# The last megabyte of a weight stream, loaded as sixteen transfers of eight partitions

## The chip, the core and the metric

The kernel runs on one core of one Trainium2 chip. The metric is the device time of one execution in microseconds: the median of three runs is 1696.63 (1695.11 to 1699.48). The trace is of one further execution under the hardware profiler, with a time of its own.

## The reference

One layer of a diffusion trunk over 256 latent tokens and 256 context tokens, with D = 2048, in float32. What is computed, cut to what matters:

```
u      = modulate(rms_norm(x), ...)            # c @ w_mod gives six vectors
mix    = [neighbourhood attention | two-way retention](u @ w_in) @ w_out
h      = x + gate * mix
u2     = modulate(rms_norm(h), ...)
# expert choice: each of 16 experts takes its 32 best tokens
xe     = u2[idx]                                # (16, 32, 2048)
hid    = silu(xe @ w_gate[e]) * (xe @ w_up[e])  # 2048 x 1024 each
ye     = (hid @ w_down[e]) * gates              # 1024 x 2048
out    = rms_norm(h + gate2 * scatter_add(ye))
```

Each expert has 24 MiB of weights (three matrices of 8 MiB), 384 MiB for the sixteen.

## The kernel before

The first 740 us compute the modulation vectors, the projections, attention and retention. The rest, the expert stage, goes through the 16 experts in order, each with 32 tokens. Its weights stream from HBM into a ring of six buffers of 2 MiB (`ring`, `ring_b`, `ring_c`), used in turn. An expert has twelve items of 2 MiB: four of w_gate, four of w_up, four of w_down. SP (SyncE) issues every item as one DMA of 128 partitions and 16 KiB a partition, once TensorE has counted up `moe_used` for the item that lay in the buffer before (lines 513 to 524, helper `expert_item`). Nothing else is on SP's queue in this stage.

TensorE takes an item as soon as its semaphore `ring_full` has the full count: 32 matmuls for gate and up items, whose columns are then summed (lines 931 and 956), and for a w_down item matmuls of the 32 hidden columns (line 885). VectorE weights the product (`yy`, line 1632), TensorE scatters it over the 256 tokens with a one-hot matmul (`combine`, line 868, four matmuls of 2 x 2 parts for each of four column blocks) and VectorE adds it to `h` (line 1640).

The last expert is different in its down part. Its weights are stored a second time as `w_down_last`, eight pieces j = 0 to 7 of 1 MiB, 128 rows of 8 KiB (2,048 float32) each: j = 0 to 3 hold the left 1,024 columns of the result, j = 4 to 7 the right ones. `last_down_item` (line 489) issues them in pairs into the two halves of a buffer, each half with its own semaphore. `down_columns` (lines 891 to 907) waits for each piece, does its eight matmuls (line 901), and combines the two left column blocks behind j = 5 and j = 6, and the two right ones at the end, behind j = 7. Then come the tail: VectorE and GpSimd finish the norm (lines 1709 to 1717, 1793, 1795), ScalarE does a part (line 1245), and SP stores the output in four transfers (line 535).

Semaphores of transfers count to 16 for each transfer, so the wait for a piece is for 16 above what was there before (`fills[s] + 16` at line 896 for the odd pieces).

The load of `mrow` at line 1140 is named by the prediction, too. It stands in ScalarE's queue long before the expert stage, and is the one load of few partitions: `mrow[0:P:32, m, :]` from `b_row[m]`, four rows of 512 float32, for m = 0 and 1.

Of the kernel before, what the change touches and what calls it, by code (L numbers as in the profile page):

```python
# [13 lines left out]
P = 128  # L14
# [36 lines left out]
CHUNKS = KC  # L51
MIX_FROM = 11
SPLIT, SPARE, EARLY = 3, 7, 9
NA_BLOCKS = {3: 0, 6: 1}
RET_BLOCKS = {9: 0, 13: 1}

# [17 lines left out]
def place(b, k):  # L74

    return 2 * k + b if b < PAIRED else CHUNKS * b + k
# [103 lines left out]
def build(nc, x, x_cols, cond, w_mod_a, w_mod_b, b_row, w_in, rpb, w_out,  # L180
# [115 lines left out]
    def sem(name):  # L296
        return es.enter_context(nc.semaphore(name))
# [9 lines left out]
    ring_full = [sem(f"ring_full{i}") for i in range(12)]  # L307
# [46 lines left out]
    slot, fill, fills, free_at = [], [], [0] * 12, [-99] * 12  # L354
# [62 lines left out]
    RING = len(moe_pairs)  # L417

    def slot_buf(s):
        return ring[:, s, :] if s < 8 else (ring_b if s < 10 else ring_c)[:, s % 2, :]  # L420

    def ring_place(i):

        return i - (i > SPLIT) - (i > SPARE) - (i > EARLY)
# [19 lines left out]
    def pair_buf(d):  # L444
        both = ring[:, 2 * d:2 * d + 2, :] if d < 4 else (ring_b if d == 4 else ring_c)[:, :, :]
        return both.rearrange("p s c -> p (s c)")
# [11 lines left out]
    @block.sync  # L458
    def _(sp):
        for j in range(4):  # L460
            sp.dma_start(xnT[:, 4 * j:4 * j + 4, :].rearrange("p k t -> p (k t)"), x_cols[j]).then_inc(tok_in[j], 16)
        for n, (kind, b, q) in enumerate(items):
            if fill[n] > 16:

                k0, b0, q0 = items[max(i for i in range(n) if slot[i] == slot[n])]
                if k0 == "mod" and b0 < MOD_BEFORE:
                    sp.wait_ge(mod_item_used, 4 * b0 + q0 + 1)
                elif k0 == "mod":
                    sp.wait_ge(mod_mac, KC * (b0 - MOD_BEFORE) + 2 * q0 + 2)
                else:  # L470
                    sp.wait_ge(lo_split, place(b0, 4 * q0 + 3) + 1)
            if kind == "mod" and b < MOD_BEFORE:
                src = w_mod_a[b, q]
            elif kind == "mod":
                src = w_mod_b[b - MOD_BEFORE, q]
            else:
                src = w_in[b, q] if b < NB else w_out[b - NB, q]
            sp.dma_start(slot_buf(slot[n]), src).then_inc(ring_full[slot[n]], 16)

        def expert_item(e, i, at_):  # L480

            d = moe_pairs[at_ % RING]
            src = (w_gate, w_up, w_down)[i // 4][bass.ds(e, 1), i % 4]
            sp.dma_start(pair_buf(d), src.rearrange("a p n -> (a p) n")).then_inc(ring_full[2 * d], 16)

        def last_down_item(j):

            s = 2 * moe_pairs[(5 + j // 2) % RING] + j % 2
            sp.dma_start(slot_buf(s), w_down_last[j]).then_inc(ring_full[s], 16)


        sp.wait_ge(chunk_used, CHUNKS * NB)
        sp.dma_start(early[:, :], w_down[0, EARLY - 8]).then_inc(early_full, 16)
        sp.wait_ge(ret_out, 8)
        sp.wait_ge(ret_gated, 2)
        ring_items = [i for i in range(16) if i not in (SPLIT, SPARE, EARLY)]
        for i in ring_items[:RING]:
            d = moe_pairs[ring_place(i)]
            if d < 2:
                for s in (2 * d, 2 * d + 1):  # L500
                    _, b0, q0 = items[max(n for n in range(n_items) if slot[n] == s)]
                    sp.wait_ge(lo_split, place(b0, 4 * q0 + 3) + 1)
            if d == 4:
                sp.wait_ge(chunk_used, CHUNKS * (NB + NO))
                for s in range(2):
                    sp.dma_start(halves[s][:, :], w_gate[0, SPLIT][:, 2048 * s:2048 * s + 2048]).then_inc(half_full[s], 16)
            if d == 5:
                sp.wait_ge(r_pe, 1)
            expert_item(0, i, ring_place(i))
        sp.wait_ge(h_sq, 2 * NO)  # L510
        sp.wait_ge(r_pe, 1)
        sp.dma_start(spare[:, :], w_up[0, SPARE - 4]).then_inc(spare_full, 16)
        for n in ring_items[RING:]:
            sp.wait_ge(moe_used, ring_items[ring_place(n) - RING] + 1)
            expert_item(n // 12, n % 12, ring_place(n))
        with sp.Fori(0, E - 2) as e:
            for n in range(16, 28):
                sp.wait_ge(moe_used, e * 12 + (n - RING + 1))
                if n in (20, 24):
                    sp.sem_inc(down_begun, 1)  # L520
                expert_item(e + n // 12, n % 12, n - 3)
        for i in range(4, 8):
            sp.wait_ge(moe_used, 12 * (E - 1) + i - RING + 1)
            expert_item(E - 1, i, i - 3)
        for j in range(8):
            if j % 2 == 0:
                sp.wait_ge(moe_used, 12 * (E - 1) + 8 + j // 2 - RING + 1)
            last_down_item(j)
        for i, (t, half) in enumerate(((1, 0), (0, 0), (1, 1), (0, 1))):
            cs = slice(1024 * half, 1024 * half + 1024)  # L530
            if i == 1:
                sp.wait_ge(f_out_a, 1)
            else:
                sp.wait_ge(f_out, max(i, 1))
            sp.dma_start(out_v[t][:, cs], h2n[:, t, cs]).then_inc(out_done, 16)
        sp.wait_ge(out_done, 64)
# [3 lines left out]
    def _(pe):  # L540
# [65 lines left out]
        def turn_tile(b, i):  # L606

            m, t = n_kq[b] + i, turn_order(b)[i]
            wait_evacuated(pe, b, t)
            if BLOCKS[b][0][1] == "r" and t < 2:  # L610
                pe.wait_ge(roped, n_rope[b] + t + 1)
            if m >= 2:
                wait_turned_read(pe, m - 2)
            pe.wait_ge(mod_add, sums_by(b + 1, 4 + i))
            for hh in range(4):
                last = nc.tensor.transpose(bank[6 + m % 2][:, P * hh:P * hh + P], tmp[:, stage_of(b, t), P * hh:P * hh + P], ident)
            last.then_inc(kq_turned, 1)
# [153 lines left out]
        for b in range(PAIRED, NB + NO):  # L771
            for k in range(KC):
# [7 lines left out]
                if (b, k) in MOD_SUMS:  # L780
                    n_mixed = 4 * sum(1 for nb in NA_BLOCKS if nb < b or (nb, KC - 1) == (b, k))
                    if n_mixed:
# [4 lines left out]
                if prev in kq_blocks and 4 <= k < 4 + tiles_of(prev):  # L787
                    turn_tile(prev, k - 4)
                if b in NA_BLOCKS:
                    g = NA_BLOCKS[b]  # L790
                    if 4 <= k < 12:
# [5 lines left out]
                if b in RET_BLOCKS:  # L797
                    g = RET_BLOCKS[b]
# [64 lines left out]
        def combine(g, ei, cb):  # L863

            pe.wait_ge(y_ok, g * 16 + (4 * ei + cb + 2))
            pe.wait_ge(comb_add, g * 32 + (8 * ei + max(2 * cb - 2, 1)))
            for t in range(2):
                mm((bank[cb] if t else bank[6 + cb % 2])[:, :], gcur[:, P * t:P * t + P], yy[:, cb, :],  # L868
                   start=True, stop=True).then_inc(comb, 1)
# [21 lines left out]
        def down_columns(g, ei):  # L891

            for j in range(8):
                half, r = j // 4, j % 4
                s = 2 * moe_pairs[(5 + j // 2) % RING] + j % 2
                pe.wait_ge(ring_full[s], 16 * 8 * g + fills[s] + 16 * (2 * ei + (5 + j // 2) // RING + 1) if j % 2 == 0 else fills[s] + 16)
                w = slot_buf(s).rearrange("p (k c) -> p k c", k=2)
                for n in range(2):
                    for kk in range(2):
                        quad = 2 * ((r + n) % 2) + kk  # L900
                        last = mm(bank[2 * half + n][32 * quad:32 * quad + 32, :], hT[:, 2 * r + kk, :],  # L901
                                  w[:, kk, 512 * n:512 * n + 512], start=r < 2, stop=r >= 2)
                last.then_inc(moe_used, 1)
                if j in (5, 6):
                    combine(g, ei, j - 5)
            combine(g, ei, 2)
            combine(g, ei, 3)
# [69 lines left out]
    def _(act):  # L977
# [70 lines left out]
        def query_tile(b, t):  # L1048
            act.wait_ge(kq_turned, n_kq[b] + t + 1)
            src = bank[6 + (n_kq[b] + t) % 2][:, :].rearrange("p (h n) -> p h n", h=4)  # L1050
            a(qT[:, :, P * t:P * t + P], src, ACT.Copy, scale=SCALE).then_inc(kq_act, 1)
# [93 lines left out]
        for b in range(PAIRED, NB + NO):  # L1145
            prev = b - 1
            for k in range(KC):
# [18 lines left out]
                if prev in kq_blocks and BLOCKS[prev][0][0] == "q" and 4 <= k < 6:  # L1166
                    query_tile(prev, k - 4)
                if b in NA_BLOCKS:
                    g = NA_BLOCKS[b]
                    if 4 <= k < 12:  # L1170
# [78 lines left out]
    def _(dve):  # L1249
# [265 lines left out]
        for b in range(PAIRED, NB + NO):  # L1515
            prev = b - 1
            for k in range(KC):
                if k == 0 and 0 <= prev < NB:
                    evacuate(prev)
                if prev in RET_BLOCKS and k == 9:  # L1520
                    ret_mixed(RET_BLOCKS[prev], 0)
                    ret_mixed(RET_BLOCKS[prev], 1)
                if b in NA_BLOCKS:
                    g = NA_BLOCKS[b]
# [332 lines left out]
```

## Time and profile before

| | |
|---|---|
| median of 3 runs | 1696.63 us (1695.11 to 1699.48) |
| profiled execution, its own time | 1697.75 us |
| span of the profile | 1696.0 us |
| PE busy | 1435.1 us, 85% |
| PEld | 847.9 us, 50% |
| DVE | 714.7 us, 42% |
| ACT | 335.3 us, 20% |
| POOL | 105.5 us, 6% |
| HBM read | 589.69 MB, mean of the DMA traffic 350 GB/s |

PE is TensorE's matmuls, PEld its weight loads, DVE VectorE, ACT ScalarE, POOL GpSimd, SP SyncE; SPq is SP's issuing of a DMA. Times are in us from the start of the span, L901 is line 901 of the kernel. The span leaves out what lies around the first and the last instruction, 1.75 us of the profiled execution. A chain of waits follows the work that ended last backwards, at each step to what released it. "DMA to landing" is the time from the issue of a transfer to its last completion.

### The profile page before, as it was taken

The page shows a single profiled execution, that of the slowest core. Times are in us where ns is not written, and L with a number is a line of the kernel's source. Part 1 is how long each engine was busy: PE and PEld are TensorE (multiplying, and loading weights), DVE is VectorE, ACT ScalarE, POOL GpSimd, SP SyncE. Part 2 cuts the span into 40 slices and gives each one's busy share as a digit, 9 for nine tenths or more (in the row PEclk, how much of TensorE's full clock was granted, in tenths as well). Part 3 has the DMA queues.
Part 4 walks back from the last instruction along what each step waited for, and adds up shares of the span by engine and source line. Part 5 has one row for each costly group of instructions (what it writes and reads, how often), then busy time and mean ns, then how long its engine had stood idle before and what let it go on. Part 6 is the DMA issues. An engine that isn't in the chain of part 4 may idle for free. (4 is left out here: it accounts for less than half of the span.)

```text
span 1696.0 us, 19468 instructions
## 1 busy us (share of the span) xinstructions
PE 1435.1 (85%) x7868; PEld 847.9 (50%) x7868; DVE 714.7 (42%) x1167; ACT 335.3 (20%) x582; POOL 105.5 (6%) x83
## 2 busy tenths in 40 slices
PE   8999999999999999979877777767787676877675
PEld 6678788878888777754313242321432122332212
DVE  4446777678768777561222122202221120422023
ACT  3333333243333345531000000000000000000001
POOL 0000000013312240000000000000000000000001
PEclk7999999999999999988878798778878897987878
DMA  9996658657646755699999999999999999999995
GB/s 397 420 421 224 225 199 302 227 216 255 241 173 237 286 197 199 213 407 371 413 428 426 430 427 427 429 426 428 427 429 426 428 429 426 428 428 427 429 427 238
DMA packets 55107, 593.02 MB, mean 350 GB/s; under 512 B 6248, under 2 KB 6376, under 8 KB 7152
## 3 DMA queue, kind: packets, MB, share of 16 engines
q1 hardware_dynamic: 53712, 585.13, 84.7%
q10 hardware_dynamic: 1312, 6.68, 1.0%
q8 instruction: 64, 1.05, 0.2%
q14 instruction: 19, 0.16, 0.0%
HBM read 589.69 MB, written 2.10 MB: 349 GB/s over the span
## 5 line engine op out<-in xcount | busy, mean ns | idle before, releaser
L931 PE MATMUL bank<-ring,xg 128*32 128x512 f32 x1264 | 191.3, 739 | 113.3 <-DMA ring<-in_w_up 76.5
L1338 DVE TENSOR_TENSOR whl<-ring,whl 128x512 fp32r<-128x512 f32 x276 | 207.7, 756 | 135.1 <-ACT whl L1016 133.9
L1016 ACT ACTIVATE whl<-ring 128x512 fp32r<-128x512 f32 x276 | 173.5, 630 | 267.1 <-PE bank L600 213.3
L598 PE MATMUL bank<-whl,uh 128*128 128x512 f32 x512 | 206.6, 403 | 1.7 <-DVE vv L1367 0.7
L600 PE MATMUL bank<-whl,ul 128*128 128x512 f32 x512 | 199.8, 390 | 0.0
L599 PE MATMUL bank<-whl,uh 128*128 128x512 f32 x512 | 199.6, 390 | 0.0
L1684 DVE COPY gup<-bank 128x512 f32<-128x512 f32 x32 | 22.1, 692 | 389.4 <-PE bank L931 389.4
L931 PEld LDWEIGHTS bank<-ring,xg 128*32 128x32 f32 x1264 | 38.7, 122 | 251.3 <-DMA ring<-in_w_up 125.1
L1321 DVE SCALAR_TENSOR_TENSOR part<-ring,csT,part 128x1024 f32<-128x1024 f32 x104 | 141.7, 1363 | 0.1
L1231 ACT ACTIVATE gup<-bank 128x512 f32<-128x512 f32 x32 | 18.7, 597 | 604.4 <-PE bank L931 604.4
L885 PE MATMUL bank<-ring,hT 128*32 128x512 f32 x720 | 103.2, 711 | 39.5 <-DMA ring<-in_w_down 38.5
L868 PE MATMUL bank<-yy,gcur 128*128 128x512 f32 x256 | 121.0, 626 | 13.3 <-DVE yy L1632 13.3
L1632 DVE TENSOR_TENSOR yy<-bank,m 128x512 f32<-128x512 f32 x64 | 39.8, 684 | 197.4 <-PE bank L885 191.6
L598 PEld LDWEIGHTS bank<-whl,uh 128*128 128x128 f32 x512 | 96.2, 188 | 25.8 <-issue 2.3
L600 PEld LDWEIGHTS bank<-whl,ul 128*128 128x128 f32 x512 | 96.1, 188 | 20.7
L599 PEld LDWEIGHTS bank<-whl,uh 128*128 128x128 f32 x512 | 96.3, 188 | 19.0 <-issue 0.5
L931 PE MATMUL bank<-ring_b,xg 128*32 128x512 f32 x496 | 70.2, 691 | 31.6 <-DMA ring_b<-in_w_up 31.6
L868 PEld LDWEIGHTS bank<-yy,gcur 128*128 128x128 f32 x256 | 49.6, 200 | 91.3 <-issue 53.4
L594 PE MATMUL bank<-uh,whl 128*128 128x512 f32 (+1 forms) x256 | 90.7, 354 | 0.7 <-DVE kT L1349 0.4
L595 PE MATMUL bank<-uh,whl 128*128 128x512 f32 (+1 forms) x256 | 86.3, 337 | 0.0
L596 PE MATMUL bank<-ul,whl 128*128 128x512 f32 (+1 forms) x256 | 86.1, 336 | 0.0
L885 PEld LDWEIGHTS bank<-ring,hT 128*32 128x32 f32 x720 | 24.5, 130 | 119.1 <-issue 59.1
(246 smaller groups left out, 1630.6 us busy)
## 6 DMA issues: line engine op xcount, KB each, us to landing
ring<-in_w_up SPq DMA_DIRECT2D x46, 2048.0 KB, 25.6
ring<-in_w_down SPq DMA_DIRECT2D x45, 2048.0 KB, 26.0
ring<-in_w_gate SPq DMA_DIRECT2D x33, 2048.0 KB, 25.1
ring<-in_w_mod_b SPq DMA_DIRECT2D x63, 1024.0 KB, 5.2
ring<-in_w_in SPq DMA_DIRECT2D x53, 1024.0 KB, 5.1
ring_b<-in_w_up SPq DMA_DIRECT2D x16, 2048.0 KB, 22.7
ring_b<-in_w_gate SPq DMA_DIRECT2D x15, 2048.0 KB, 25.8
ring_c<-in_w_gate SPq DMA_DIRECT2D x15, 2048.0 KB, 20.9
```

The lines of the kernel that those rows point to most:

```text
L594: mm(to, wh[:, cols], hi[:, k, 0:n], start=k == 0 and not (shared and t >= 2), stop=False)
L595: mm(to, wl[:, cols], hi[:, k, 0:n], start=False, stop=False)
L596: last = mm(to, wh[:, cols], lo[:, k, 0:n], start=False, stop=k == KC - 1 and not (shared and t < 2))
L598: mm(ps, hi[:, k, cols], wh, start=k == 0, stop=False)
L599: mm(ps, hi[:, k, cols], wl, start=False, stop=False)
L600: last = mm(ps, lo[:, k, cols], wh, start=False, stop=k == KC - 1)
L868: mm((bank[cb] if t else bank[6 + cb % 2])[:, :], gcur[:, P * t:P * t + P], yy[:, cb, :], start=True, stop=True).then_inc(comb, 1)
L885: last = mm(bank[cb][32 * quad:32 * quad + 32, :], hT[:, r, :], w[:, r % 2, 512 * cb:512 * cb + 512], start=r < 4, stop=r >= 4)
L931: last = mm(bank[2 * m + half][32 * kk:32 * kk + 32, :], xg[:, 4 * j + kk, CAP * ei:CAP * ei + CAP], parts[kk // of][0][:, kk % of, 512 * ...
L1016: a(whl[:, cidx % (AHEAD + 1), 0, :], slot_buf(slot[n])[:, 512 * (k % 4):512 * (k % 4) + 512], ACT.Copy).then_inc(hi_split, 1)
L1321: ins = v.scalar_tensor_tensor(out=acc, in0=w, scalar=csT[:, k, 0:1], in1=acc, op0=ALU.mult, op1=ALU.add)
L1338: v.tensor_tensor(whl[:, cidx % (AHEAD + 1), 1, :], slot_buf(slot[n])[:, 512 * (k % 4):512 * (k % 4) + 512], whl[:, cidx % (AHEAD + 1), 0, ...
```

## The change

A new constant gives the number of partitions of one transfer of the last piece. The last of the eight pieces, j = 7, is issued as 16 transfers of 8 partitions (64 KiB) each, from partition 0 upwards, all on the same semaphore; j = 0 to 6 stay one transfer each. The wait for j = 7 is for 16 x 16 above what was there before.

```diff
--- before.py
+++ after.py
@@ -51,6 +51,7 @@
 CHUNKS = KC
 MIX_FROM = 11
 SPLIT, SPARE, EARLY = 3, 7, 9
+LAST_ROWS = 8
 NA_BLOCKS = {3: 0, 6: 1}
 RET_BLOCKS = {9: 0, 13: 1}
 
@@ -486,7 +487,9 @@
         def last_down_item(j):
 
             s = 2 * moe_pairs[(5 + j // 2) % RING] + j % 2
-            sp.dma_start(slot_buf(s), w_down_last[j]).then_inc(ring_full[s], 16)
+            rows = P if j < 7 else LAST_ROWS
+            for p in range(0, P, rows):
+                sp.dma_start(slot_buf(s)[p:p + rows, :], w_down_last[j, p:p + rows, :]).then_inc(ring_full[s], 16)
 
 
         sp.wait_ge(chunk_used, CHUNKS * NB)
@@ -893,7 +896,7 @@
             for j in range(8):
                 half, r = j // 4, j % 4
                 s = 2 * moe_pairs[(5 + j // 2) % RING] + j % 2
-                pe.wait_ge(ring_full[s], 16 * 8 * g + fills[s] + 16 * (2 * ei + (5 + j // 2) // RING + 1) if j % 2 == 0 else fills[s] + 16)
+                pe.wait_ge(ring_full[s], 16 * 8 * g + fills[s] + 16 * (2 * ei + (5 + j // 2) // RING + 1) if j % 2 == 0 else fills[s] + 16 * (1 if j < 7 else P // LAST_ROWS))
                 w = slot_buf(s).rearrange("p (k c) -> p k c", k=2)
                 for n in range(2):
                     for kk in range(2):
```

## Rows read from the trace of the kernel before

**Rows 1.** The page: 40 equal slices, busy tenths of TensorE, of the DMA engines, GB/s

```profile
PE   8999999999999999979877777767787676877675
...
DMA  9996658657646755699999999999999999999995
GB/s 397 420 421 224 225 199 302 227 216 255 241 173 237 286 197 199 213 407 371 413 428 426 430 427 427 429 426 428 427 429 426 428 429 426 428 428 427 429 427 238
```

**Rows 2.** Chain of waits from 1640 us: start, length, what

```profile
1647.50 0.33 SPq L489
...
1647.87 25.42 DMA ring<-in_w_down_last
...
1673.33 1.06 PE bank L901 x8
1674.40 1.91 PE bank L868 x4
1676.31 1.00 PE bank L901 x8
1677.31 1.91 PE bank L868 x4
1679.22 1.04 PE bank L901 x8
...
1689.61 0.66 DVE h2n L1717
```

**Rows 3.** Timeline: start, length, engine, line, operation, count, idle time before and its releaser

```profile
1673.33 1.06 PE L901 MATMUL bank<-ring,hT 128*32 128x512 f32 x8 [1.16 <-DMA ring<-in_w_down_last]
...
1676.24 1.07 PE L901 MATMUL bank<-ring,hT 128*32 128x512 f32 x8
1677.24 1.98 PE L868 MATMUL bank<-yy,gcur 128*128 128x512 f32 x4
...
1679.15 1.06 PE L901 MATMUL bank<-ring,hT 128*32 128x512 f32 x8
```

**Rows 4.** Line 489's issues of j = 6 and j = 7: nanoseconds, start, time to landing

```profile
L489 SPq DMA_DIRECT2D ring<-in_w_down_last x1: 328/328/328, 1652.4 to 1652.4; - x1
DMA to landing us min/median/max: 23.4/23.4/23.4
...
L489 SPq DMA_DIRECT2D ring<-in_w_down_last x1: 434/434/434, 1652.8 to 1652.8; - x1
DMA to landing us min/median/max: 25.4/25.4/25.4
```

**Rows 5.** Stretches: length, busy us of each engine, clock, DMA share, GB/s

```profile
1667.00:1669.00 2.00, 2.00 (x16) 0.62 (x12) 0.00 (x0) 0.00 (x0) 0.00 (x0) 0.50 1.00 418
1669.00:1670.00 1.00, 1.00 (x8) 0.22 (x4) 0.00 (x0) 0.00 (x0) 0.00 (x0) 0.50 0.73 303
1671.00:1672.00 1.00, 1.00 (x12) 0.16 (x8) 0.60 (x1) 0.00 (x0) 0.00 (x0) 1.00 0.49 205
1673.00:1674.00 1.00, 0.67 (x8) 0.16 (x8) 0.00 (x0) 0.00 (x0) 0.00 (x0) 1.00 0.53 221
1675.00:1675.50 0.50, 0.50 (x3) 0.24 (x2) 0.01 (x1) 0.00 (x0) 0.00 (x0) 1.00 0.32 131
1676.00:1677.00 1.00, 1.00 (x9) 0.16 (x8) 0.83 (x2) 0.72 (x2) 0.65 (x1) 1.00 0.08 33
1677.00:1678.00 1.00, 1.00 (x6) 0.49 (x3) 0.04 (x1) 0.72 (x2) 1.00 (x2) 1.00 0.04 16
```

**Rows 6.** DMA packets from 1600 to 1630 us, full transfers only

```profile
DMA packets 882, 12.85 MB, mean 428 GB/s; under 512 B 98, under 2 KB 98, under 8 KB 98
```

**Rows 7.** Line 1140's two loads of four rows, and the packets of ScalarE's queue, q10

```profile
L1140 ACTq DMA_DIRECT2D mrow<-in_b_row x2: 512/804/1096, 129.7 to 130.8; - x2
...
q10 hardware_dynamic: 16, 0.02, 4.0%
```

**Rows 8.** DMA packets from 1671 to 1675 us: count, MB, share of 16 engines

```profile
DMA packets 114, 0.85 MB, mean 213 GB/s; under 512 B 10, under 2 KB 10, under 8 KB 10
...
q1 hardware_dynamic: 114, 0.85, 50.6%
```

**Rows 9.** What SP's queue waited for from 1590 us: us, times, longest

```profile
SPq L535 <- DVE h2n L1717: 36.2, 2, 35.8
```

## The prediction

> **What bounds the kernel now.** I read the page's 40 slices first. From slice 21 on, the 16 DMA engines are busy 90% or more and the kernel takes in 426 to 430 GB/s, while TensorE falls to seven tenths [rows 1]: the expert stage is bound by the weight stream, and only the last slice, with the tail of the kernel, leaves the stream. The chain of waits of the last 50 us says where the stream hands over to compute: the transfer issued at 1647.87 us is followed for 25.42 us, to 1673.29, and from there on everything is compute, without another transfer, to the end [rows 2]. Line 489 issues the eight one-megabyte pieces j = 0 to 7 of the last expert's down weights; the one at 1647.87 is the sixth, j = 5. So the last wait that sets the end is for j = 5. The timeline shows how the next two stand: the matmuls of j = 6 start at 1676.24 and those of j = 7 at 1679.15, each straight behind the four combine matmuls of 1.98 us, with TensorE never idle [rows 3].
>
> The changed transfer is j = 7. Its issue was at 1652.8 and it landed 25.4 us later, at 1678.2; j = 6 was issued at 1652.4 and landed 23.4 us later, at 1675.8 [rows 4]. Against their matmuls, j = 7 has 1679.15 - 1678.2 = 0.95 us of slack and j = 6 has 1676.24 - 1675.8 = 0.4 us. That slack is the first number of the sum.
>
> The table of stretches shows what the 16 engines do then. Up to 1669 they are all busy; from 1671 to 1675 the DMA share is 0.49 to 0.53 at 205 to 221 GB/s, half of 418; then it fades, with 0.04 to 0.08 (about one engine in 16) to nearly 1678 [rows 5]. So eight engines finish their part of the whole stream by about 1670, and the other eight, the late half, run on to 1675 or later, one of them to almost 1678: it is the late half that sets when j = 5, 6 and 7 land. Which engines are late no view says.
>
> **The change, part by part.**
> 1. How many engines one small transfer uses. In a stretch of full transfers the stream has 882 packets, 98 of them under 512 B and 784 whole rows [rows 6]: eight rows to one small completion packet, so a transfer of 128 rows is spread over 16 engines with eight rows each. The nearest row to the new form is the load of four rows into mrow: two of them leave 16 packets on their queue (4 rows and 4 completion packets each) [rows 7], so four rows went over four engines with one row each. I take it that eight rows go over eight engines, one row each.
> 2. What the last megabyte then takes. In 1671 to 1675 there are 114 packets, 104 of them rows of 8 KB, in 50.6% of 16 engines [rows 8]: 0.506 x 16 x 4 / 104 = 0.311 us a row. Before: 8 x 0.311 = 2.49 us on each of 16 engines. After: if the same eight engines get all 16 transfers, 16 x 0.311 = 4.98 us on each of them and nothing on the rest. The bound below is that the eight change from transfer to transfer, or that a row is split: 2.49 us again.
> 3. The 16 issues. A large transfer costs SP 0.33 to 0.43 us [rows 4]; the two four-row ones cost their engine 0.51 and 1.10 us [rows 7]. Fifteen more issues are 15 x 0.33 = 5 us at least and 15 x 1.10 = 16.5 us at most, so the last leaves by 1652.8 + 0.4 + 16.5 = 1669.7. The engines reach the last rows only near the end of the stream, after 1675, and SP then sits 35.8 us until the outputs at 1689 [rows 9]. Both ends cost nothing. If SP took over 1.6 us each, the last issue would come after 1677 and the term would show.
> 4. The wait of line 896 now counts 16 x 16 on a semaphore that TensorE alone reads at that place. It is one wait as before; behind it stand the eight matmuls of j = 7, the combine of the last two column blocks, and with them the whole tail. Each microsecond that j = 7 lands after 1679.1 is one microsecond of the kernel. j = 0 to 6 are issued before it and are untouched, except through contention (rivals).
> 5. Whose engines. If the eight are the late half, its engines reach the last megabyte at about the same time as before, and need 4.98 us in place of 2.49: j = 7 lands at 1678.2 + 2.49 = 1680.7, 0.05 us later its matmuls start, 1680.75 - 1679.15 = +1.6 us. If they are the early half, the 4.98 us start at about 1669.5 - 2.5 = 1667 and end near 1672 to 1675, before they are wanted: 0. The two are about as likely by the rows. I take +1.6, since contention, of which part 6 speaks, moves the second case the same way.
> 6. Rows of eight neighbouring partitions. Before, an engine always had its own eight rows. Now eight engines write into one group of eight partitions at once and move on to the next together. No row of the trace shows this. From below it costs 0 (each engine keeps 0.311 us a row). From above, if such a group takes one row at a time, the megabyte takes 128 x 0.311 = 39.8 us and j = 7 lands near 1673 + 39.8 = 1712.8, +34 us. The rows nearest to it are those of the tail itself, where eight engines keep 0.311 us each; I put it at no more than a small loss in the forecast and give it a rival.
>
> The Trainium skill, "DMA: Bandwidth & Descriptors", section "Why a DMA increments its semaphore by 16 and not by 1", says that the number of engines is the largest up to 16 that divides the slowest dimension, and that on SP's queue these are always the lowest-numbered. Part 1 stands without it. With it the bound of 2.49 us in part 2 would go, and the sum would be 4.98 us for certain.
>
> The sum: +1.6 us. The profiled execution took 1697.75 us (span 1696.0), 1.1 above the median of the three runs, 1696.63. The changed kernel would have a profiled span of about 1697.6 and a median of 1696.63 + 1.6 = **1698.2 us**.
>
> **Rivals.**
> A. The early half gets the megabyte, or the late half is relieved. j = 7 then leaves the late engines and lands early. For it: half of the engines are idle from 1670 on. But j = 5 is issued before j = 7 and its landing at 1673.29 is what releases the chain, so nothing is gained; and from 1670 to 1676 the early engines write into partitions that the late ones are also filling with j = 5 and j = 6, which can cost up to the 2.49 us of work moved ahead of them. 0 to +2.5, 1696.6 to 1699.1.
> B. Crowding, the other side: slower than can be missed. The mechanism: eight engines in step send their rows into one group of eight partitions, which takes them at less than the pace of eight engines; on the late half nothing hides it. At twice 0.311 us a row, 16 rows are 9.95 us, j = 7 lands at 1678.2 + 9.95 - 2.49 = 1685.7, and the kernel ends at +6.6, 1703.2. It passes 5 us from 0.53 us a row on. For it: the eight rows are of one transfer and start together. Against it: the engines run up to a few us apart by then [rows 5], so they do not all meet.
> The Trainium skill, "SBUF — State Buffer", section "Can I just issue two DMAs to hit both halves?", speaks against the change: the write ports are picked by the partition span of one transfer, and only one that spans all 128 hits them all. By its map in the section "Door 1: The DMA port swizzle" eight partitions lie on two ports, four engines to each; at an engine's row time from the rows that would be up to 16 x 4 x 0.311 = 19.9 us. No row here shows it.
> C. It does not do what it says: the eight rows are still spread over 16 engines. 0, 1696.6.
> D. A gain. At most the start of j = 7 could come earlier, but it stands behind the combine that starts at 1677.24 and takes 1.98 us [rows 3], after j = 6, itself behind j = 5. No more than about 1 us, 1695.6, unless j = 5 too lands earlier, for which nothing speaks.
>
> **How the numbers follow.** Less than 0.3%, 5.1 us, can't be told from no change. Forecast 0.40; A 0.20; B 0.27, of which 0.22 pass 5.1 us; C 0.06; D 0.07, of which I leave 0.03 for a gain over 5.1 us that I can't name. Faster 0.03, same 0.75, slower 0.22. The three runs before lie within 1695.1 to 1699.5, so 1695.2 is the low end; the high end takes in B to a little past its price, 1704.5. The forecast's own range is 1696.0 to 1700.0.
>
> **What would show each step.** In the trace of after: SP issues 16 transfers of 64 KB from 1652.8 on, by 0.4 to 1.1 us each (part 3). The share of the DMA engines falls from 1.0 to about 0.5 near 1667 instead of 1669.5 and stays there to about 1678 (late half, forecast), or stays near 1.0 to about 1672 and then falls to 0.5 (early half, A). Small packets: 128 completion packets for the last megabyte are eight engines a transfer, 256 are C. Mean time of a row near 0.31 us is no crowding, 0.5 or more is B. TensorE waits 1.6 us for line 489's transfer before j = 7 (forecast), not at all (A, C), or over 5 us (B). The wait for j = 5 must stay near 1673.3; if it moves by more than the landing of j = 7 does, the prediction's premise that only the last transfer changes is wrong.

## The result, and the profile after

The changed kernel takes 1701.55 us in the median of seven runs (1700.19 to 1704.37), the kernel before 1698.47 in seven runs beside them (1695.11 to 1699.67). The ratio is 1.0026, with a 95% interval of 1.0016 to 1.0035: 4.4 us slower, 2.7 to 5.9. It is not the quotient of the two medians, which lie 3.1 us apart; both figures are inside the interval. That is less than 0.3% and yet not nothing. The profiled execution took 1701.31 us with a span of 1699.5, against 1697.75 and 1696.0: 3.5 us more in the span. The views of this section are of the profiled execution of after.

The page of the kernel after, against [rows 1]: TensorE's slices move by a tenth here and there, the DMA engines' not at all, and in the last slice the stream delivers 213 GB/s instead of 238 at the same "5". Most of that says nothing: the last slice of after starts 3.4 us later, at 1657.0 instead of 1653.6, and 3.4 us of a stream of 418 GB/s are 1.4 MB, more than the 1.1 MB that the slice is short of. What does say something is the "5", as many busy engines for fewer bytes. But a fortieth of the span is too coarse for this change.

```profile
PE   8999999999999999979877877867786767877765
...
DMA  9996658657646755699999999999999999999995
GB/s 398 420 421 220 225 198 304 229 210 260 235 173 246 286 187 206 221 406 371 411 427 427 428 427 429 427 427 428 420 430 427 428 427 429 426 428 428 427 426 213
```

The timeline of after, TensorE at the last three pieces (its matmuls alone: start, length, engine, line, ..., in brackets the idle time before and who ended it), answers to [rows 3]:

```profile
1675.55 1.07 PE L904 MATMUL bank<-ring,hT 128*32 128x512 f32 x8 [2.62 <-DMA ring<-in_w_down_last]
1676.55 1.99 PE L871 MATMUL bank<-yy,gcur 128*128 128x512 f32 x4
1678.50 1.07 PE L904 MATMUL bank<-ring,hT 128*32 128x512 f32 x8
1679.50 1.98 PE L871 MATMUL bank<-yy,gcur 128*128 128x512 f32 x4
1682.65 1.06 PE L904 MATMUL bank<-ring,hT 128*32 128x512 f32 x8 [1.17 <-DMA ring<-in_w_down_last]
```

Read the starts one below the other. j = 5 starts at 1675.55, where it was 1673.33: +2.22. j = 6 follows at 1678.50, +2.26, behind the combine and without a wait of its own. j = 7 starts at 1682.65, where it was 1679.15: +3.50, since TensorE waits another 1.17 us for the small transfers. From there to the end it is 16.85 us in both. So the loss has two terms: some 2.2 us are already there before the piece that was changed is wanted, because j = 5, whose transfer was not touched and was issued earlier, lands later; 1.2 us come with j = 7 itself.

The chain of waits of after (start, length, what), against [rows 2]: it now ends in the last small transfer, and SP's issues stand in it only because the chain must go back somewhere.

```profile
1651.17 2.25 SPq L492
...
1653.47 0.56 SPq L492
...
1660.85 21.76 DMA ring<-in_w_down_last
...
1682.65 1.11 PE bank L904 x8
```

The stretches of after (length, busy us of TensorE, its weight loads, VectorE, ScalarE, GpSimd, then TensorE's granted clock, DMA share, GB/s), against [rows 5]:

```profile
1666.00:1668.00 2.00, 1.55 (x8) 0.40 (x12) 0.39 (x1) 0.00 (x0) 0.00 (x0) 0.50 0.98 410
1668.00:1670.00 2.00, 2.00 (x16) 0.54 (x12) 0.00 (x0) 0.00 (x0) 0.00 (x0) 0.50 1.01 328
1670.00:1672.00 2.00, 2.00 (x24) 0.51 (x20) 0.00 (x0) 0.00 (x0) 0.00 (x0) 0.87 0.96 258
1672.00:1674.00 2.00, 0.93 (x12) 0.02 (x4) 1.29 (x2) 0.00 (x0) 0.00 (x0) 1.00 0.82 193
1674.00:1676.00 2.00, 0.45 (x4) 0.16 (x8) 0.00 (x0) 0.00 (x0) 0.00 (x0) 1.00 0.84 201
...
1680.00:1682.00 2.00, 1.48 (x4) 0.38 (x2) 1.17 (x2) 0.57 (x3) 1.65 (x2) 1.00 0.10 41
```

Set the last two columns side by side. At 1668 to 1670 the engines are all busy and move 328 GB/s where a busy stream moved 418. At 1672 to 1676 they are 82 to 84% busy and move about 200 GB/s, what eight engines moved before at a share of 0.49 to 0.53. Some 13 engines are busy in place of eight, for the same bytes: each row takes longer. The packets of 1672 to 1676 say how much:

```profile
DMA packets 146, 0.79 MB, mean 197 GB/s; under 512 B 50, under 2 KB 50, under 8 KB 50
...
q1 hardware_dynamic: 146, 0.79, 83.3%
```

96 rows of 8 KiB in 0.833 x 16 x 4 us of engine time are 0.555 us a row, against 0.311 [rows 8]. And the end, 1678.5 to 1682:

```profile
DMA packets 41, 0.16 MB, mean 47 GB/s; under 512 B 21, under 2 KB 21, under 8 KB 21
...
q1 hardware_dynamic: 41, 0.16, 11.4%
```

Here 1.8 engines (0.114 x 16) are left and take 0.114 x 16 x 3.5 / 20 = 0.319 us a row: no crowding any more. There is one completion packet to each row, so a small transfer leaves one row and one completion on each of its engines: eight rows, eight engines. And it tells whose they are. A late engine that gets the small transfers has 16 of these rows at the end and is through some 2.5 us after one that has eight; had all eight late ones got them, the share would be 0.5. It is two engines: of the eight that get the last megabyte two are of the late half and six of the early one. e7 below counts them a second way: while its small transfers run, the share is 0.88, 14 engines of 16, which are the late eight and six more.

### The profile page after: what moved, and what is told of

Read it like the earlier page. It is cut to its first block and busy times, and to the rows that moved or that the text cites. A ratio compares the mean times of both kernels' runs of the same rounds, so it can differ in the third digit from the quotient of the medians.

```text
span 1699.5 us, 19483 instructions
## 1 busy us (share of the span) xinstructions
PE 1445.7 (85%) x7868; PEld 853.5 (50%) x7868; DVE 716.1 (42%) x1167; ACT 334.9 (20%) x582; POOL 105.5 (6%) x83
## 5 line engine op out<-in xcount | busy, mean ns | idle before, releaser
L871 PE MATMUL bank<-yy,gcur 128*128 128x512 f32 x256 | 126.0, 648 | 13.3 <-DVE yy L1635 13.3
L959 PEld LDWEIGHTS bank<-small,gup 128*128 128x128 f32 x512 | 77.5, 243 | 9.1 <-ACT gup L1234 9.1
```

## The experiments

All experiments were timed in five rounds beside the kernel before; e8 to e11 have five to seven executions each, the others ten to twelve. "j = 5 after j = 1" is a ruler inside one profile: the landing of j = 5 less the landing of j = 1, each from its issue and its time to landing. j = 1 lands at 1663, before the last megabyte is reached, so the ruler is free of shifts further up. It is 9.9 us before the change and 12.4 after. For j = 1 the view of issues of after reads

```profile
L492 SPq DMA_DIRECT2D ring_c<-in_w_down_last x1: 432/432/432, 1637.4 to 1637.4; - x1
DMA to landing us min/median/max: 25.7/25.7/25.7
```

The diffs are against the changed kernel. Where a diff only adds lines, they stand in place of its loop, behind an `if j < 7:` that issues the other pieces as before. In the last column stands TensorE's idle time that one of these transfers ended; waits under half a microsecond are left out. It is no measure of the loss by itself, since a wait also vanishes when TensorE comes late: in e1 its granted clock was 0.50 from 1666 to 1670 and 0.51 to 1672, and it reached j = 5 after that had landed.

| kernel | ratio, 95% interval | about us | j = 5 after j = 1 | wait in its profile |
|---|---|---|---|---|
| kernel before | 1 | 0 | 9.9 | 1.2 (j = 5) |
| changed kernel | 1.0026, 1.0016 to 1.0035 | +4.4 | 12.4 | 2.6 (j = 5), 1.2 (j = 7) |
| e1, 8 rows only | 0.9998, 0.9989 to 1.0008 | -0.3 | 9.9 | none |
| e3, both sides spread | 1.0013, 1.0005 to 1.0022 | +2.2 | 11.1 | 0.9 (j = 6), 1.3 (j = 7) |
| e4, source spread | 1.0029, 1.0020 to 1.0039 | +4.9 | 13.7 | 2.1 (j = 5) |
| e5, destination spread | 1.0018, 1.0009 to 1.0027 | +3.1 | 12.3 | 1.3 (j = 5) |
| e6, reversed | 1.0024, 1.0015 to 1.0033 | +4.1 | 15.2 | 3.1 (j = 4), 1.3 (j = 5) |
| e2, 16 rows | 1.0019, 1.0010 to 1.0028 | +3.2 | 12.1 | 1.2 (j = 5), 0.7 (j = 6) |
| e7, partitions 0 to 63 | 1.0008, 0.9998 to 1.0017 | +1.4 | 10.2 | none |
| e8, partitions 64 to 127 | 1.0040, 1.0026 to 1.0053 | +6.8 | 14.7 | 3.2 (j = 5) |
| e9, 0 to 63, neighbours | 1.0033, 1.0021 to 1.0045 | +5.6 | 13.1 | 0.8 (j = 4), 2.4 (j = 5) |
| e10, upper half in one | 1.0029, 1.0017 to 1.0041 | +4.9 | 13.7 | 1.6 (j = 4), 2.2 (j = 5) |
| e11, two halves | 1.0030, 1.0019 to 1.0041 | +5.1 | 13.5 | 1.8 (j = 5) |
| e12, cut by columns | 1.0001, 0.9992 to 1.0010 | +0.2 | 10.3 | 0.6 (j = 5) |

The intervals are about a thousandth wide to each side, so neighbours in the table are often not apart; the argument rests on e1, e7 and e12 against the changed kernel, e8, e9 and e11. The upper end of e7's interval just touches the lower end of the changed kernel's.

**e1: how much could be had or lost at all.** Only the first eight rows of the last megabyte are loaded, and the wait is for 16 again.

```diff
-            for p in range(0, P, rows):
-                sp.dma_start(slot_buf(s)[p:p + rows, :], w_down_last[j, p:p + rows, :]).then_inc(ring_full[s], 16)
+            sp.dma_start(slot_buf(s)[0:rows, :], w_down_last[j, 0:rows, :]).then_inc(ring_full[s], 16)
```

> Leaves out 120 of the 128 rows of the last megabyte (one transfer of 8 partitions, and the wait for 16). It is the floor: what the last megabyte can cost or give at all. Theory W (write side: rows of the small transfers crowd in the partitions they are written to) and theory R (read side: they crowd in HBM) both expect j = 5 to land as in the kernel before, about 1673.3, TensorE not to wait for j = 7, and the time of the kernel before, -0.5 to 0 us. Theory Q (the 16 transfers hurt by their number on SP or in the queue, not by their rows) expects the same. If the time falls by 2 us or more, the last megabyte held up j = 5 in the kernel before too, and the premise of the prediction was wrong.

Measured: 1697.2 us, no difference from before. The last megabyte as one transfer costs nothing that a measurement shows, so there was nothing to gain in it, and the +4.4 us are wholly a cost of how it is loaded. Two of its stretches:

```profile
1668.00:1670.00 2.00, 2.00 (x12) 0.39 (x8) 0.00 (x0) 0.00 (x0) 0.00 (x0) 0.50 0.51 213
...
1672.00:1674.00 2.00, 2.00 (x21) 0.48 (x16) 1.03 (x2) 0.00 (x0) 0.00 (x0) 1.00 0.13 53
```

At 1668 to 1670 the late half works alone, at a share of 0.51 and 213 GB/s, and by 1672 it is nearly through with j = 0 to 6. In after the same two microseconds have 16 busy engines and 328 GB/s, not twice 213, and the late half is still at j = 5 in 1675.

**e3, e4, e5: which side of the transfer crowds.** Sixteen transfers of eight rows as in the changed kernel, but the eight rows lie four apart (b + r, b + r + 4, ... within a block of 32), in HBM and in SBUF (e3), in HBM alone (e4) or in SBUF alone (e5). e4 and e5 put rows in other partitions than the reference wants.

```diff
# e3
+            for b in range(0, P, 32):
+                for r in range(4):
+                    sp.dma_start(slot_buf(s)[b + r:b + 32:4, :], w_down_last[j, b + r:b + 32:4, :]).then_inc(ring_full[s], 16)
# e4, in the loop for n in range(16), with b = 32 * (n // 4) + n % 4
+                sp.dma_start(slot_buf(s)[8 * n:8 * n + 8, :], w_down_last[j, b:32 * (n // 4) + 32:4, :]).then_inc(ring_full[s], 16)
# e5, in the same loop
+                sp.dma_start(slot_buf(s)[b:32 * (n // 4) + 32:4, :], w_down_last[j, 8 * n:8 * n + 8, :]).then_inc(ring_full[s], 16)
```

> 16 transfers of eight rows as in the changed kernel, but the eight rows of one lie four partitions apart (b + r, b + r + 4, ... of each 32), in HBM and in SBUF. Theory W expects the mean row from 1672 to 1676 to fall from 0.55 us to under 0.40, j = 5 to be waited for 0 to 1 us longer than in the kernel before (the changed kernel: 2.2 later), and the end at +1 to +2.5 us of the kernel before, since the engines that get the transfers still carry 16 rows of 0.31 us and not 8. Theory R expects the same, for the sources are spread too; the next two runs tell them apart. Theory Q (number of transfers) expects no change from the changed kernel: +3 to +4.5 us, rows of 0.55 us.

> The eight rows of a transfer are read four rows apart in HBM but written to eight neighbouring partitions (the rows of the last megabyte are thereby permuted, which changes the values and not the work). Theory W expects what the changed kernel shows: rows of 0.5 to 0.6 us, j = 5 about 2.2 us late, +3 to +4.5 us. Theory R expects rows under 0.40 us and +1 to +2.5 us. Theory Q: +3 to +4.5.

> The eight rows of a transfer are read from 64 KiB in one piece in HBM but written four partitions apart (rows of the last megabyte permuted, the work the same). Theory W expects rows under 0.40 us, j = 5 no more than 1 us late, +1 to +2.5 us. Theory R expects rows of 0.5 to 0.6 us and +3 to +4.5 us. Theory Q: +3 to +4.5.

Measured: +2.2, +4.9 and +3.1 us. Spreading the source alone changes nothing for the better (e4 stands with the changed kernel), spreading the destination lowers the cost in both kernels that do it. Their intervals touch those of the others, and by the plain medians e3 is 3.2 us above the kernel before, no less than the changed kernel's 3.1, so the times alone are an indication and no more. The two stretches of e4 and e5 in which the small transfers begin, in this order, tell the sides apart:

```profile
1666.00:1668.00 2.00, 1.35 (x8) 0.40 (x12) 0.42 (x1) 0.14 (x1) 0.00 (x0) 0.50 0.91 250
```

```profile
1666.00:1668.00 2.00, 1.85 (x12) 0.54 (x16) 0.09 (x1) 0.00 (x0) 0.00 (x0) 0.50 0.89 365
```

With neighbours as the destination the stream falls to 250 GB/s although the source is spread; with neighbours as the source and a spread destination it moves 365 at the same share, 0.32 us a row. So the rows crowd where they are written and not where they are read. The stretches of e3 showed the rest:

```profile
1668.00:1670.00 2.00, 2.00 (x12) 0.39 (x8) 0.00 (x0) 0.00 (x0) 0.00 (x0) 0.50 0.97 406
1670.00:1672.00 2.00, 2.00 (x16) 0.56 (x12) 0.00 (x0) 0.00 (x0) 0.00 (x0) 0.50 0.91 344
1672.00:1674.00 2.00, 1.94 (x24) 0.31 (x19) 0.89 (x2) 0.00 (x0) 0.00 (x0) 0.96 0.91 188
```

While the small transfers fill the lower partitions the stream keeps 406 GB/s at a share of 0.97. Then the same engines come to the upper ones, and with the same share the rate falls to 188. Spreading cures the first half and not the second. The expectation of under 0.40 us a row from 1672 to 1676 is missed with it: 89 rows in 0.864 x 64 us are 0.62 us a row in e3, and 75 rows in 0.514 x 64 us are 0.44 in e5.

**e6 and e2: order and size.** e6 issues the sixteen transfers from partition 120 down; e2 makes eight transfers of 16 partitions (LAST_ROWS = 16), with which every engine has eight rows again.

```diff
# e6
-            for p in range(0, P, rows):
+            for p in range(P - rows, -1, -rows):
# e2
-LAST_ROWS = 8
+LAST_ROWS = 16
```

> The changed kernel with its 16 transfers in the opposite order, partitions 120 to 127 first. Theory W2 expects the writes into partitions 64 to 127 to meet more of j = 5: its wait is 1 to 2 us longer than in the changed kernel (start 3 to 4 us later than before), and the end 0.5 to 2 us above the changed kernel, +4.5 to +6 us of the kernel before. Theory M expects the changed kernel's time, +3 to +4.5 us, and j = 5 at +2.2.

> The last megabyte as 8 transfers of 16 partitions. By theory W2 every engine has eight rows of the last megabyte again, so nothing is doubled on the late engines; but rows of 16 neighbouring partitions still crowd, and the early engines write half of theirs into partitions 64 to 127. It expects j = 5 to start 1 to 2.5 us late, no further wait before j = 7, and an end at +1 to +2.5 us. The plain doubling of the prediction (no crowding, 16 rows on the late engines) expects 0.

Measured: e6 +4.1 us, the same as the changed kernel. Of its expectation one half holds: with the upper partitions first, while the late engines still have more in their queues, j = 5 lands 15.2 us after j = 1 instead of 12.4. The other half, a longer time than the changed kernel's, is not shown: the medians lie 5.1 us above the kernel before, the ratio says 4.1 with an interval of 2.5 to 5.6, and the changed kernel has 2.7 to 5.9. Nor does the time have to grow by the whole 2.8 us, for e6 waits for j = 4 and j = 5 and no longer for j = 7, so that the 1.2 us of the changed kernel are in them already. Its profiled execution, 1705.56 us, ran the matmuls of j = 4 and j = 5 at a granted clock of 0.50, in 1.93 us instead of 1.07, so its later times do not compare. e2 took +3.2 us, more than was expected of it, and its ruler reads 12.1 us: with no engine having more rows than before, nearly the whole delay of j = 5 remains. So the doubled rows of eight engines are not what delays j = 5.

**e7, e8, e9: the place alone.** All 128 rows go into one half of the partitions; the second 64 rows go into the same half of another buffer that is free by then (SP waits for it). 16 transfers, eight engines each and the bytes are as in the changed kernel; j = 7 is computed from wrong rows. e7 and e8 keep rows four apart and differ in the half; e9 is e7 with eight neighbouring partitions a transfer, and eight neighbouring rows as its source, which by e4 against e5 makes no difference.

```diff
+            for n in range(16):
+                if n == 8:
+                    sp.wait_ge(moe_used, 12 * (E - 1) + 7)
+                dst = slot_buf(s if n < 8 else 2 * moe_pairs[3])
+                a, b = 0 + 32 * (n // 4 % 2) + n % 4, 32 * (n // 4) + n % 4      # e7; e8 has 64 in place of 0
+                sp.dma_start(dst[a:a - n % 4 + 32:4, :], w_down_last[j, b:b - n % 4 + 32:4, :]).then_inc(ring_full[s], 16)
# e9, in place of the last two lines, with a, b = 8 * (n % 8), 8 * n
+                sp.dma_start(dst[a:a + 8, :], w_down_last[j, b:b + 8, :]).then_inc(ring_full[s], 16)
```

> 16 transfers of eight rows, sources as in e3_both_spread, but all rows are written to partitions 0 to 63, four apart: those of rows 64 to 127 into another ring buffer that is free by then (so half of j = 7's matmul input stays old: the values change, the work does not). Theory W2 (what delays j = 5 and j = 6 is that small transfers write into partitions 64 to 127, which the late engines are still filling; the rest of the loss is two late engines with 16 rows in place of 8) expects j = 5 to start at most 0.5 us later than in the kernel before, rows of the small transfers near 0.31 us, over 350 GB/s from 1668 to 1672, and an end at +1 to +1.7 us. Theory M (any 128 rows in small transfers slow the late engines, wherever they are written) expects what e3_both_spread showed, +2.2 us or more.

> As e7_low_partitions, but all rows are written to partitions 64 to 127 (again half of them into the other buffer; half of j = 7's input stays old). Theory W2 expects j = 5 to start 2 to 4 us later than in the kernel before, rows of 0.5 us and more, about 200 GB/s from 1668 to 1676, and an end at +4 to +7 us. Theory M expects the same as e7_low_partitions within 1 us.

> Transfers of eight neighbouring partitions as in the changed kernel, but all of them in partitions 0 to 63 (rows 64 to 127 go to those of another ring buffer that is free by then; half of j = 7's input stays old). It takes the late engines' partitions out and leaves the crowding of eight rows in one group. Theory W2a (only the late engines' partitions matter) expects what e7_low_partitions gave: no wait for j = 5, +0.5 to +1.7 us. Theory W2b (the crowding of neighbours matters by itself) expects rows of about 0.5 us in a stretch from 1668 to 1672 and under 330 GB/s there, with j = 5 still less than 1 us late, since the late engines write elsewhere, and an end at +0.5 to +2.5 us.

Measured: +1.4 us (e7, not apart from before), +6.8 (e8), +5.6 (e9). Two of the eleven executions of e7 took 5084 and 5778 us and are left out; the only other execution of this kind is one of the kernel before, beside e1 and e3 to e5, with 1872.74 us. None of the three is explained. The stretches of e7:

```profile
1666.00:1668.00 2.00, 2.00 (x12) 0.52 (x16) 0.00 (x0) 0.00 (x0) 0.00 (x0) 0.50 0.89 373
1668.00:1670.00 2.00, 2.00 (x20) 0.47 (x16) 0.00 (x0) 0.00 (x0) 0.00 (x0) 0.78 0.88 369
```

of e8:

```profile
1668.00:1670.00 2.00, 2.00 (x14) 0.39 (x8) 0.00 (x0) 0.00 (x0) 0.00 (x0) 0.50 0.92 193
1670.00:1672.00 2.00, 2.00 (x16) 0.51 (x12) 0.00 (x0) 0.00 (x0) 0.00 (x0) 0.67 0.88 180
```

and of e9:

```profile
1668.00:1670.00 2.00, 2.00 (x12) 0.40 (x9) 0.00 (x0) 0.00 (x0) 0.00 (x0) 0.50 0.95 242
1670.00:1672.00 2.00, 2.00 (x16) 0.51 (x12) 0.00 (x0) 0.00 (x0) 0.00 (x0) 0.58 0.94 229
```

The share is about 0.9 in all three; the rate is 370 GB/s in e7, 180 to 193 in e8 and 229 to 242 in e9. The packets of 1668 to 1670, first e7, then e9:

```profile
DMA packets 134, 0.74 MB, mean 369 GB/s; under 512 B 44, under 2 KB 44, under 8 KB 44
...
q1 hardware_dynamic: 134, 0.74, 88.5%
```

```profile
DMA packets 86, 0.48 MB, mean 242 GB/s; under 512 B 27, under 2 KB 27, under 8 KB 27
...
q1 hardware_dynamic: 86, 0.48, 94.6%
```

90 rows in 0.885 x 32 us of engine time are 0.315 us a row in e7, and 59 rows in 0.946 x 32 are 0.513 in e9. So there are two ways to crowd. In e9 it is eight engines in eight neighbouring partitions at once. In e8 the rows of one transfer lie as wide apart as in e7, and come from the same places in HBM, and yet it crowds: from 1668 to 1672 its 91 rows in 0.903 x 64 us are 0.635 us a row, twice the free time. It is not the upper half itself that is slow: from 1679 to 1681.5, when only the last small transfers are left, the same kind of row takes 0.080 x 16 x 2.5 / 10 = 0.32 us. What differs is who else writes there. And the engines that still carry j = 5 and j = 6 pay too, since TensorE waits for j = 5:

```profile
1676.35 1.06 PE L910 MATMUL bank<-ring,hT 128*32 128x512 f32 x8 [3.19 <-DMA ring<-in_w_down_last]
```

in e8, and in e9

```profile
1677.56 1.06 PE L909 MATMUL bank<-ring,hT 128*32 128x512 f32 x8 [2.35 <-DMA ring<-in_w_down_last]
```

For e9 the theory of that moment was that neighbours among themselves are harmless to j = 5 as long as they keep to the lower half. It falls: the ruler reads 13.1 us. The doubled rows of eight engines fall as the main cost by e7, which has them too and costs +1.4 us.

**e10, e11, e12: few transfers, and the cut in the other direction.** e10 loads partitions 64 to 127 as one transfer and the lower half as eight spread ones; e11 is two transfers of 64 partitions; e12 is two transfers of 128 partitions and 4 KiB a partition.

```diff
# e10, wait for 16 * 9
+            sp.dma_start(slot_buf(s)[64:128, :], w_down_last[j, 64:128, :]).then_inc(ring_full[s], 16)
+            for n in range(8):
+                b = 32 * (n // 4) + n % 4
+                sp.dma_start(slot_buf(s)[b:b - n % 4 + 32:4, :], w_down_last[j, b:b - n % 4 + 32:4, :]).then_inc(ring_full[s], 16)
# e11
-LAST_ROWS = 8
+LAST_ROWS = 64
# e12, wait for 16 * 2
+            for c in range(0, 2048, 1024):
+                sp.dma_start(slot_buf(s)[:, c:c + 1024], w_down_last[j, :, c:c + 1024]).then_inc(ring_full[s], 16)
```

> Partitions 64 to 127 of the last megabyte in one transfer, 0 to 63 in eight transfers of eight rows four apart. Work complete. By W2 the early engines put only 4 rows each into partitions 64 to 127 and the two late engines that get small transfers carry 4 + 8 = 12 rows and not 16: j = 5 starts 0.5 to 1.5 us late, end +0.5 to +2 us, below e3_both_spread's +2.2. The plain doubling without crowding expects +0 to +0.5.

> The last megabyte as two transfers of 64 partitions. Sixteen engines with 4 rows in each, so nothing is doubled. W2 expects the early engines to put 4 rows each into partitions 64 to 127, j = 5 at most 1 us late, end 0 to +1.5 us, less than e2_sixteen_rows (+3.2). A cost by the number of transfers alone expects about 0.

> The last megabyte as two transfers again, as in e11_two_halves (+5.1 us), but cut by columns: 128 partitions and 4 KiB a row in each, so every engine writes only the partitions that it writes in a full transfer. Theory C (collisions: engines that write into partitions of one another's slow each other and, by a jam, the late engines too) expects the kernel before: over 400 GB/s up to about 1668, no rise of the wait for j = 5, -1 to +1 us. Theory Q (a cut costs, whichever way) expects +4 to +6 us.

Measured: +4.9, +5.1 and +0.2 us. e10 and e11 missed their expectations: I had taken a transfer of 64 partitions to be as harmless as one of 128. The stretches of e11 and of e12, in this order, are the shortest demonstration in the study:

```profile
1666.00:1668.00 2.00, 1.82 (x12) 0.52 (x16) 0.12 (x1) 0.00 (x0) 0.00 (x0) 0.50 1.06 234
1668.00:1670.00 2.00, 2.00 (x16) 0.48 (x12) 0.00 (x0) 0.00 (x0) 0.00 (x0) 0.50 1.02 229
```

```profile
1666.00:1668.00 2.00, 2.00 (x16) 0.45 (x12) 0.00 (x0) 0.00 (x0) 0.00 (x0) 0.50 1.00 412
1668.00:1670.00 2.00, 2.00 (x20) 0.56 (x16) 0.00 (x0) 0.00 (x0) 0.00 (x0) 0.84 0.68 283
```

Both have two transfers of 512 KiB. In e12 each transfer spans the 128 partitions as all the other pieces do, so that every engine should still write its own eight (no view shows which these are), and the stream keeps 412 GB/s. In e11 sixteen engines share 64 partitions: the same share of 1.0, and 234 GB/s.

The Trainium skill, "SBUF — State Buffer", section "Can I just issue two DMAs to hit both halves?", treats two transfers to disjoint halves as something that brings little, since they serialize. Here it is worse than that: two halves cost 5.1 us, 3.0 thousandths with an interval of 1.9 to 4.1, with the transfers queued ahead of them slowed: j = 5 lands 13.5 us after j = 1 instead of 9.9.

## Why the prediction was right in sign and short in size

The forecast was +1.6 us, the result +4.4 (+3.1 by the medians): the sign and the range hold, the size does not. Of the 3.35 us between 1698.2 and 1701.55 some 1.8 are no matter of the mechanism, since the kernel before stood at 1698.47 this time and not at 1696.63.

- **Eight engines a transfer (part 1).** Holds: one row and one completion packet on each engine, 1.8 engines at the end, and rival C falls. The rule of the Trainium skill, "DMA: Bandwidth & Descriptors", section "Why a DMA increments its semaphore by 16 and not by 1" (the largest divisor up to 16), agrees with this. It says lowest-numbered engines; no view numbers them.
- **0.311 us a row, 4.98 us for 16 rows (part 2).** The row time holds where nobody is in the way: 0.319 at the end of after, 0.315 in e7. Elsewhere it does not (part 6).
- **Sixteen issues hidden (part 3).** Holds in effect: SP is done by 1661.4, before the early half reaches the last megabyte. One issue took 2.25 us, above my upper bound of 1.10 for one, the other fifteen 0.30 to 0.58.
- **One wait, and what is behind it (part 4).** The tail behind j = 7 is 16.85 us in both profiles. But the sentence "j = 0 to 6 are issued before it and are untouched, except through contention" is where the prediction failed. The prediction named the test itself: the wait for j = 5 must stay near 1673.3. It moved to 1675.55.
- **Whose engines (part 5).** Late half or early half was the wrong question: it is six of one and two of the other. The two late ones with 16 rows instead of eight are the term that was forecast at +1.6, and 1.2 us stand before j = 7 in after; that the two are close is luck. The last landing of j = 7 less that of j = 1 is 14.8 us before, 16.4 in e7 (double rows and hardly a collision), 18.2 in e2 and 18.5 in e11 (collisions and no double rows) and 19.5 in after. So double rows by themselves delay j = 7 by 1.6 us and not by 2.49, for the two engines are not the last two of the late half (16 rows at 0.311 us before 1676.98, where j = 7 lands in e7, they begin at 1672.0, and j = 6 lands at 1673.3), and in e7 TensorE does not wait for j = 7 at all. The 1.2 us need the collisions too. The other six are the ones of rival A, which "write into partitions that the late ones are also filling with j = 5 and j = 6". Rival A priced this at 0 to +2.5 us; its place in after is the +2.22 us before j = 5.
- **Rows of neighbouring partitions (part 6).** The mis-sized term: "no more than a small loss" was 0.311 us a row against a measured 0.555 over 1672 to 1676. Rival B had the row time (its 0.53 us a row is passed) and the wrong place: it put the loss on the late half after j = 6, where nothing hides it. In truth most crowding happens before 1676, on both halves, and what reaches the end is what it takes from j = 5, and from j = 7 behind it.

So the outcome is a sum of what had stood as forecast, A and B, each for a part: 2.2 us from collisions that hold back j = 5, and 1.2 us before j = 7, where collisions and two engines with double rows come together. e7 takes the collisions away and keeps the double rows, e2 and e11 take the double rows away and keep collisions; e12 has neither. Their times (+1.4, +3.2, +5.1, +0.2 us) go by the collisions. The warning of the Trainium skill, "SBUF — State Buffer", section "Can I just issue two DMAs to hit both halves?", quoted under rival B, was right in direction; the port map of its section "Door 1: The DMA port swizzle" (eight neighbouring partitions on two ports, four engines on each) agrees in direction with e7 against e9, 0.315 us a row against 0.513. The size does not: 19.9 us for the megabyte, the estimate from it, was not seen, for in after the small transfers land from 1669.7 to 1682.6, within 13 us, part of that at full pace.

What stays open: by what way a collision slows engines that write elsewhere, as in e9, where the engines of j = 5 and j = 6 mostly fill other partitions than the small transfers (that the late engines' own partitions are mostly 64 to 127 is concluded from e7 against e8, no view shows it). It does slow all of them: of the 148 rows of e9 that start from 1668 to 1673, those of the late engines among them, none takes under 0.388 us, where a free row takes 0.31. Open are also the one issue of 2.25 us and the three long executions. No version beat the kernel before, and e1 says why: even without the last megabyte there is nothing to be had at this place, since j = 5 lands no earlier for it (9.9 us after j = 1 in both).

## What to carry to other kernels

A transfer over all 128 partitions seems to give each DMA engine partitions of its own. Where such a transfer must be cut while others are in flight, cut it by columns and not by partitions: here, for two parts at the end of a saturated stream, the first cost +0.2 us and the second +5.1. A small transfer at the end of a queue is not only judged by when it lands itself: look at what is queued ahead of it, for its collisions are paid by the whole stream. And a busy DMA share is not throughput: read the share and the GB/s together, and their quotient against a stretch that runs freely.

## What the runs showed of the hardware

- With the engines busy the stream moves 410 to 418 GB/s with rows of full transfers, 229 to 242 with two transfers of 64 partitions or with eight neighbours a transfer, and 180 to 193 where spread small transfers meet the late engines' partitions, all at shares of 0.88 to 1.06.
- A saturated stream ends with its engines in two groups, the later eight some 4 to 5 us behind the others [rows 5]; with eight rows a transfer and one row an engine, the eight engines that are chosen are two of the later and six of the earlier group (1.8 busy engines at the end of after, 14 in e7).
- Crowding is on the write side: 0.91 of the engines' time moved 250 GB/s with a spread source and neighbouring destinations (e4), 0.89 moved 365 the other way round (e5).
- SP's issue of 64 KiB over eight engines took 0.30 to 0.58 us and once 2.25, hardly more than the 0.33 to 0.43 of a megabyte over 16 [rows 4].
